# Two small tiles moved from ahead of the stages' memory to the end of SBUF in a float32 transformer kernel

### What does this kernel compute?

```python
def first_block(x, ...):                       # D = 1024, D_FF = 2816
    f = swiglu(rmsnorm(x, g1), w_gate, w_up, w_down)
    x = x + 0.5 * rmsnorm(f, g2)
    qkv = rmsnorm(x, g3) @ w_qkv               # 8 + 8 heads of 64: dense GQA and dilated windows
    heads = concat(gqa(rope(qa), rope(ka), va), dilated_mixture(rope(qb), rope(kb), vb))
    x = x + rmsnorm(heads @ w_out, g4)
    f = swiglu(rmsnorm(x, g5), w_gate2, w_up2, w_down2)
    return x + 0.5 * rmsnorm(f, g6)

def hybrid_layer(x, ...):                      # twice
    proj = rmsnorm(x, g) @ w_in                # 1024 x 8704
    a = diff_attention(...) * silu(az)
    c = short_conv(...) * silu(cz)
    r = retention(...) * silu(rz)
    merged = sum(sigmoid(gate_i) * (branch_i @ w_branch[i]) for i, branch_i in enumerate((a, c, r)))
    return x + merged @ w_out
```

### Which lines change?

`ident` and `stat` no longer stand between `g_post` and `area`; they are placed at the end of the usable SBUF, rounded down to 64 bytes. Every tile of `area` therefore lies 1216 bytes (512 + 704) lower. x, `xt`, the ring and the gains keep their places and fill whole multiples of 2 KB, so `area` lay 1216 bytes beyond such a step from x and now lies on one. The bound of `on` is written for the new end. No instruction, size or wait changes.

```diff
         gains_at = place[0]
         g_pre = put("g_pre", [D])
         g_post = put("g_post", [D])
-        ident = put("ident", [P])
-        stat = put("stat", [176])
         area = place[0]
...
         junk = put("junk", [D], BF16)
 
 
+        end = (arena_base + arena - size([P], F32) - size([176], F32)) // 64 * 64
+        ident = at("ident", [P], F32, end)
+        stat = at("stat", [176], F32, end + size([P], F32))
+        assert place[0] <= end
+
         def on(name, shape, kb, dtype=F32):
 
             t = at(name, shape, dtype, area + int(1024 * kb))
-            assert int(1024 * kb) + size(shape, dtype) <= arena_base + arena - area, name
+            assert area + int(1024 * kb) + size(shape, dtype) <= end, name
             return t
```

### What does the profiler show before the change?

One profiled execution on the slowest core, in us unless ns is written; L12 is line 12 of the kernel. 1 busy time (PEld: TensorE's weight loads), 2 busy tenths in 40 slices (PEclk: granted clock), 3 DMA queues, 4 the chain that ended last, 5 costly groups with the idle time before them and its releaser, 6 DMA issues.

```text
span 2133.9 us, 24509 instructions
## 1 busy us (share of the span) xinstructions
PE 2089.5 (98%) x9944; PEld 1711.0 (80%) x9944; DVE 764.8 (36%) x1269; ACT 805.3 (38%) x1416; POOL 916.6 (43%) x468
## 2 busy tenths in 40 slices
PE   7999999989988999999999999999999999999998
PEld 6888888867778888888888877888888887788886
DVE  3111100777834111100356663711133576462112
ACT  4222312457744222312535433422234444352222
POOL 4444444246742444444434432544434443254441
PEclk9999999999999999999999999999999999999999
DMA  6333323311132333323322222333233222233331
GB/s 177 93 96 99 99 98 100 104 43 40 31 99 81 97 99 99 99 90 108 114 89 70 70 75 73 99 97 92 99 111 101 79 70 70 71 98 93 95 99 69
DMA packets 244112, 191.26 MB, mean 90 GB/s; under 512 B 6432, under 2 KB 208800, under 8 KB 243616
## 3 DMA queue, kind: packets, MB, share of 16 engines
q1 hardware_dynamic: 244000, 189.70, 28.8%
HBM read 187.58 MB, written 2.10 MB: 89 GB/s over the span
## 4 chain that ended last, share of the span: by engine, by line
PE 92%; DVE 4%; ACT 2%; DMA 1%; issue 1%; POOL 0%; SPq 0%; DVEq 0%; ACTq 0%
PE bank L1557 29%; PE bank L1558 28%; PE bank L1559 28%; PE bank L1551 3%; PE bank L1755 1%; PE bank L1909 1%; PE bank L1775 1%; PE bank L1782 0%; DVE x_tok L1095 0%; DVE xn L1092 0%; ACT junk L726 0%; DVE probs L1260 0%; DVE t_sin L1173 0%; DVE xt_lo L1121 0%; DMA x_tok<-in_x 0%
## 5 line engine op out<-in xcount | busy, mean ns | idle before, releaser
L618 POOL TENSOR_TENSOR w_lo<-w_raw,w_hi 128x1024 fp32r<-128x1024 f32 x326 | 790.5, 2437 | 915.1 <-ACT w_hi L706 914.1
L1557 PE MATMUL bank<-xt_hi,w_hi 128*128 128x512 f32 (+1 forms) x1504 | 582.5, 387 | 13.5 <-DVE xt_lo L1121 10.8
L1558 PE MATMUL bank<-xt_lo,w_hi 128*128 128x512 f32 (+1 forms) x1504 | 577.9, 384 | 0.0
L1559 PE MATMUL bank<-xt_hi,w_lo 128*128 128x512 f32 (+1 forms) x1504 | 577.9, 384 | 0.0
L706 ACT ACTIVATE w_hi<-w_raw 128x1024 fp32r<-128x1024 f32 x326 | 341.4, 1053 | 251.5 <-DMA w_raw<-in_ffn_w_down 144.3
L1557 PEld LDWEIGHTS bank<-xt_hi,w_hi 128*128 128x128 f32 x1504 | 285.3, 190 | 77.6 <-DVE xt_lo L1121 12.0
L1559 PEld LDWEIGHTS bank<-xt_hi,w_lo 128*128 128x128 f32 x1504 | 285.2, 190 | 55.8
L1558 PEld LDWEIGHTS bank<-xt_lo,w_hi 128*128 128x128 f32 x1504 | 285.3, 190 | 53.5
L1557 PE MATMUL bank<-w_hi,xt_hi 128*128 128x512 f32 (+1 forms) x456 | 178.7, 392 | 2.1 <-POOL w_lo L618 2.1
L1559 PE MATMUL bank<-w_hi,xt_lo 128*128 128x512 f32 (+1 forms) x456 | 175.3, 384 | 0.0
L1558 PE MATMUL bank<-w_lo,xt_hi 128*128 128x512 f32 (+1 forms) x456 | 175.2, 384 | 0.0
(11 more groups left out here) (289 smaller groups left out, 2898.8 us busy)
## 6 DMA issues: line engine op xcount, KB each, us to landing
w_raw<-in_w_in SPq DMA_DIRECT2D x132, 512.0 KB, 3.8
w_raw<-in_ffn_w_down SPq DMA_DIRECT2D x44, 512.0 KB, 3.5
w_raw<-in_ffn_w_gate SPq DMA_DIRECT2D x43, 512.0 KB, 3.8
w_raw<-in_ffn_w_up SPq DMA_DIRECT2D x43, 512.0 KB, 3.9
w_raw<-in_w_out SPq DMA_DIRECT2D x24, 512.0 KB, 3.5
w_raw<-in_w_branch SPq DMA_DIRECT2D x24, 512.0 KB, 3.4
w_raw<-in_w_qkv SPq DMA_DIRECT2D x16, 512.0 KB, 3.8
x_tok<-in_x SPq DMA_DIRECT2D x4, 512.0 KB, 7.0
```

Source lines behind the costliest of these rows:

```text
L618: pool.tensor_tensor(lo_slots[i], raw_slots[i], f32(hi_slots[i]), ALU.subtract).then_inc(lo_ready, 1)
L1557: pe.matmul(out_ap, ah, bh, start=first, stop=False)
L1558: pe.matmul(out_ap, ah, bl, start=False, stop=False)
L1559: return pe.matmul(out_ap, al, bh, start=False, stop=last)
```

### How fast was the old version?

| | |
|---|---|
| median of 3 runs | 2137.8 us (2136.03 to 2138.95) |
| the profiled execution's own time | 2135.66 us |
| its span | 2133.9 us |
| PE (matmuls) busy | 2089.5 us, 98%, 9944 matmuls |
| PEld (weight loads) busy | 1711.0 us, 80% |
| DVE, ACT, POOL busy | 764.8, 805.3, 916.6 us |
| mean granted TensorE clock | 0.995 |
| chain that ended last | PE 92%, DVE 4%, ACT 2%, DMA 1%, issue 1% |

### Did it help?

Run time stayed within half a per cent, down by 0.31%.

The kernel after takes 2130.02 us (median of 11 runs, 2127.61 to 2134.12) against 2136.57 us (11 runs, 2135.23 to 2138.95): a ratio of 0.9969 (95% interval 0.9961 to 0.9978), or 6.6 us less. It is faster by 0.31%.

A forecast was written before the change was run, and what follows sets the result against it. TensorE, busy for 98% of the span, was taken to bound the kernel. Gains of 2.3, 3.8 and 2.5 us made 8.6 us; about two thirds of the sum was taken as likeliest, giving 2132 us, between 2127 and 2139 us.

The forecast's parts named there:

- The main cause: Matmuls of 512 columns with one operand in `area`: starts fall to 226.7 ns, 2.3 + 3.8 + 2.5, together 8.6 us less.
- operands in step would collide more often: Strongest way to slower: some 2000 matmuls lose 3 ns each to memory collisions, giving 2144 us; slower had chance 0.11.
- Rows and blocks straddle 2 KB steps: Operands in `area`, 1216 bytes out of step modulo 2 KB, straddle such steps; blamed for starts of 228.9 to 233.3 ns.
- The discount for a second cause: Hidden and merged values differ by 4 ns; ring distance or other engines' traffic may stay, so about two thirds was taken.
- up to 1 us from the attention stages: Attention stages, whose operands lie in `area` too, may add 1 us to the gain.
- The identity's new place: The identity may now straddle a step; its transposes stream only 128 columns, so under 1 us was taken off the gain.
- forecast of 5.8 us less: Whole kernel: the forecast time of 2132 us, with 0.52 for faster by over 0.2%.

### Why was the prediction right, and which of its steps missed?

**The main cause held.** The forecast was that TensorE bounds the kernel, that matmuls of 512 columns with one operand in the stages' memory start 2 to 7 ns later than those with both operands ahead of it, and that the change takes this away. That is what happened. From start to start the products went from 228.9 to 226.7 ns with hidden values, and from 233.3 to 226.7 ns with branches and with merged values. With the counts of 1056, 576 and 384 matmuls these are 1056 x 2.2 + 576 x 6.6 + 384 x 6.6 ns = 2.3 + 3.8 + 2.5 = 8.6 us; matmul by matmul the two traces give 2.3, 3.7 and 2.4 us, 8.4 us. With the whole memory 64 bytes higher, so that all absolute addresses change and no distance between large tiles does, the kernel took 2129.47 us; with the stages' memory alone 64 bytes higher it took 2140.30 us. So the cause is the place of one operand against the other: the stages' memory lay 1216 bytes, 192 modulo 256, out of step with x and the ring. That operands in step would collide more often, 2144 us in the forecast, did not happen: 226.7 ns in step is the shortest of these distances.

**What two read ports would make of it.** The distance was 226.7 ns in step and 228.9 to 233.3 ns out of it. The Trainium skill, page SBUF — State Buffer, section Who interferes with whom, gives TensorE two read ports, one for the moving operand and one for the weight loads, independent of each other. By that alone the place of one against the other would not change the distance, and the time would have stayed at 2136.6 us; the measurement differs and decides. The Trainium skill, page TensorE: Matmul & The Clock Gate, section Back-to-back issue gap, says that the distance in a real kernel is set by the weight load and the matmul together. The traces agree in kind: with the stages' memory moved by 64 bytes against the slabs, the distance with hidden values as weights went from 226.7 to 233.3 ns.

**"Rows and blocks straddle 2 KB steps" was wrong.** The forecast blamed this straddling for the cost. With the stages' memory 512 bytes beyond such a step, where rows of 2 KB straddle it all the same, the kernel took 2128.74 us with 226.7 ns throughout. With the hidden values alone 256 or 1024 bytes beyond it they stayed at 226.7 ns. With 1152 bytes, a multiple of 128 but not of 256, they took 232.4 ns and the kernel 2141.47 us. The old offset of 1216 bytes hurt because it is 192 modulo 256; the step for the stationary operand is 256 bytes, so a move onto any multiple of it should do the same for the hidden values.

**The discount for a second cause was wrong.** The forecast took hidden and merged values to lie equally out of step, saw 4 ns between them, concluded that distance from the ring or the traffic of other engines made the rest, and kept a third of the sum back for it. Nothing of the extra remained: all of them fell to 226.7 ns. The 4 ns go with what ran just ahead, as the timeline of PE in the kernel before shows:

```profile
1530.81 0.40 PE L1559 MATMUL bank<-br_hi,w_lo 128*128 128x512 f32 x1
1531.04 0.40 PE L1557 MATMUL bank<-w_hi,m_hi_early 128*128 128x512 f32 x1
...
1535.24 0.40 PE L1557 MATMUL bank<-w_hi,m_hi_early 128*128 128x512 f32 x1
...
1570.24 1.03 PE L1551 MATMUL bank<-ident,xn 128*128 128x128 f32 x8
...
1571.59 0.39 PE L1559 MATMUL bank<-w_hi,m_lo_early 128*128 128x512 f32 x1
...
1575.71 0.39 PE L1559 MATMUL bank<-w_hi,m_lo_late 128*128 128x512 f32 x1
```

The merged values follow a product with a branch without a break and go on at its 233.3 ns (18 steps in 4.20 us). Behind eight transposes the last 24 of the first layer, from the same tiles, take 4.12 us for 18 steps, 228.9 ns, just as hidden values do. In the second layer, where no transposes come between, all 192 stay at 233.3 ns. With the stages' memory 1152 bytes out of step it is the same: 233.3 ns first, and 232.3 ns behind the transposes, where hidden values take 232.4 ns. So at one and the same offset two distances hold, and neither the ring's distance nor other traffic is needed for the difference. What keeps a run of matmuls at the one or the other is open.

**Some terms were left out or mis-sized.** The 144 matmuls whose moving operand is a slab laid in the stages' memory (`x_hi`, `x_lo`) went from 233.3 to 226.9 ns, 144 x 6.4 ns = 0.9 us, and were in no term. The 120 with attention heads give 0.2 us. The matmuls of x in the merge stage, between the products with branches, went from 227.2 to 226.7 ns, about 0.5 us over 1056 of them; only the first five behind a branch were slower before. The up to 1 us from the attention stages did not come: from 469 to 589 us the kernel after even lost 0.3 us against the one before. The identity's new place, for which up to 1 us was taken off, cost nothing that can be seen: its transposes of `qk` took 106.9 ns before and after, and with the identity alone moved the kernel took 2137.08 us (ratio 0.9998). In all, the products give 8.4 + 0.9 + 0.2 + 0.5 = 10.0 us.

**Where the rest of the 10.0 us went: the granted clock and waits.** The median moved by 6.6 us only. The granted clock of the runs of the kernel after was 0.994 in the mean (0.992 to 0.995), against 0.995 in later runs of the kernel before. At one and the same granted clock of 0.995 the kernel before has a median of 2136.6 us (22 runs) and the kernel after 2128.4 us (4 runs): 8.2 us. So some 1.6 us of the gain are given back by the clock in the median. The two traces show in which stretches the clock differs. Before, then after (stretch: length, PE busy (matmuls), PEld, DVE, ACT, POOL, granted clock, DMA share, GB/s):

```profile
30.00:34.00 4.00, 1.50 (x13) 1.26 (x12) 1.29 (x2) 2.37 (x3) 0.00 (x0) 1.00 0.00 0
34.00:38.00 4.00, 4.00 (x35) 4.00 (x35) 0.00 (x0) 1.95 (x3) 0.33 (x1) 1.00 0.13 31
430.00:434.00 4.00, 1.91 (x9) 1.26 (x7) 3.90 (x8) 2.30 (x4) 2.40 (x2) 1.00 0.00 2
434.00:440.00 6.00, 5.97 (x19) 4.76 (x20) 5.73 (x17) 0.00 (x0) 2.36 (x1) 0.72 0.00 0
596.00:600.00 4.00, 4.00 (x25) 4.00 (x24) 2.21 (x5) 1.94 (x5) 2.78 (x4) 0.64 0.02 4
```

```profile
30.00:34.00 4.00, 1.50 (x13) 1.26 (x12) 1.29 (x2) 2.37 (x3) 0.00 (x0) 1.00 0.00 0
34.00:38.00 4.00, 4.00 (x23) 4.00 (x22) 0.00 (x0) 0.00 (x0) 0.00 (x0) 0.57 0.00 0
434.00:440.00 6.00, 5.63 (x25) 4.60 (x26) 5.76 (x15) 0.00 (x0) 2.72 (x2) 1.00 0.00 0
596.00:600.00 4.00, 2.89 (x24) 2.65 (x24) 2.19 (x4) 2.58 (x5) 2.62 (x3) 1.00 0.01 4
1222.00:1228.00 6.00, 5.17 (x30) 4.33 (x28) 2.78 (x5) 1.40 (x5) 2.39 (x1) 1.00 0.26 78
1228.00:1232.00 4.00, 4.00 (x12) 2.98 (x11) 2.63 (x5) 3.49 (x5) 1.22 (x1) 0.59 0.06 18
```

Ahead of 34 us TensorE had worked 1.50 of 4 us in both kernels, and only one of them fell. Followed matmul by matmul, the opening and the fall at 34 us cost the kernel after 2.3 us (0.8 of them because the clock first rose at 20.2 us and not at 18.6 us), and the one at 1228 us 1.7 us. The two that it was spared gave back 2.1 and 1.1 us. Between 650 and 690 us both fall twice, over somewhat different work, 0.6 us against the kernel after. That is 1.4 us net against it in this pair of executions. Single steps of more than 300 ns, the waits between products, grew by 1.1 us in all, 0.3 of them behind the hidden values. 10.0 - 1.4 - 1.1 = 7.5 us, against 7.7 us of difference between the spans. Whether the kernel after meets more such stretches because its stages now fall at other times, or by the luck of its runs, is open.

That the forecast of 5.8 us less, counted from the 2137.8 us known then, lies so near the 6.6 us measured is owed to errors that offset each other: a discount of 2.9 us that was not due and about 1.6 us of products left out on the one side, and on the other some 2.5 us of clock and waits that no term had.

### What carries over to other kernels?

Where TensorE is bound and the matmuls come back to back, read the distance between starts product by product, and compare products that differ only in where their operands lie: an odd 2 to 7 ns at full clock is no wait and shows in no list of waits. Lay all tiles that TensorE reads, stationary and moving, at multiples of 512 bytes from each other, and put small odd-sized tiles behind them and not in between; one tile of 704 bytes ahead of the stages cost 8 us of 2137 here (2136.57 us with it, 2128.74 us with it at the end). A mean duration by instruction shows less of it: with hidden values it went from 388 to 394 ns to 389 to 390 ns, since each ends at a modelled end.

### What the hardware did that was not expected

- The cost depends on the distance modulo 256 bytes and on which operand is which. With hidden values stationary and the slab moving it is 2.2 ns at 192 bytes, 5.7 ns at 128 and 6.6 ns at 64. With a branch moving and the slab stationary it is 6.6 ns at 192, 6.5 ns at 128 and 2.9 ns at 64. Taken as the stationary operand's place less the moving one's, both say the same: little at 192, most at 64 and 128. The next point has an exception.
- The offset doesn't settle the distance alone. At 192 bytes the same merged values took 233.3 ns where they followed a product with a branch at once, and 228.9 ns behind eight transposes. With the identity alone moved (704 bytes, 192 modulo 256 too) the first 48 matmuls with attention heads took 233.4 ns and later ones 229.2 ns; in the kernel before, both took about 229 ns. No run here tells what holds a run of matmuls at either.
- Products whose operands both lie in the stages' memory did not change by the move: values times turned probabilities, 128 columns, took 133.5 ns from start to start in the mean before and after. In the kernel before, those of 512 columns in one attention product were 2 to 5 ns slower for three steps behind a product of x and then at 226.7 ns (three steps from 481.54 to 482.22 us), though they lay 1216 bytes out of step with x. That agrees with a cost that depends on the distance between the two.
- A smaller offset is no smaller cost: 64 bytes out of step made the kernel 2140.30 us, 1216 bytes 2136.57 us.
